# A decoder block with retrieved experts on one core: where the second block's mixer ends, and where a third tile's expert search lies

## The edit

Block 1's steps are laid over the slots up to pair 58 of tile 1, where before they ended at pair 44; block 2's steps begin there and still end at pair 44 of tile 3. The top-k of tile 2 had all its 36 parts in tile 1; now 18 lie there, and 18 in pairs 1 to 18 of tile 2. The 36 parts for tile 3 follow in pairs 21 to 58 of tile 2 (before: 36 in pairs 16 to 57). The normalisation of tile 2's gates is done in two halves of four heads, and ScalarE waits for each.

```diff
         TOP_EACH, BLOCK_END = 9, 44
+        ENDS = (0, 58, BLOCK_END, BLOCK_END)
         GATES = ((3, 0, 1, 1), (11, 0, 2, 2), (20, 0, 4, 2), (40, 0, 6, 2),
-                 (62, 1, 0, 2), (65, 1, 2, 2), (74, 1, 4, 2), (84, 1, 6, 2))
+                 (62, 1, 0, 2), (65, 1, 2, 2), (74, 1, 4, 2), (84, 1, 6, 2),
+                 (2 * PP - 2, 2, 0, 4), (2 * PP + 22, 2, 4, 4))
...
             for i in range(1, TT - 1):
-                if i % NT == 1:
+                if i == 1:
+                    due = min(p - 43, N_PARTS // 2)
+                elif i == 2:
+                    due = min(p, N_PARTS // 2) if p <= 20 else N_PARTS // 2 + (p - 20) * N_PARTS // 38
+                elif i % NT == 1:
                     due = p - 33 if p < BLOCK_END else 10 + (p - BLOCK_END + 1) * 13 // 8
                 else:
                     due = (p - 15) * N_PARTS // 42
-                parts_at[i][p] = max(0, min(due, N_PARTS)) - sum(parts_at[i][:p])
+                parts_at[i][p] = max(0, min(due, N_PARTS * 3 // 2 if i == 2 else N_PARTS)) - sum(parts_at[i][:p])
...
         for b in range(1, NB):
-            lo = N_REST - 3 if b == 1 else NT * (b - 1) * PP - PP + BLOCK_END
-            hi = NT * b * PP - PP + BLOCK_END
+            lo = N_REST - 3 if b == 1 else NT * (b - 1) * PP - PP + ENDS[b - 1]
+            hi = NT * b * PP - PP + ENDS[b]
...
-                    elif i > 1 and p == 0:
-                        act.wait_ge(gate_step, 3 * i + 24)
+                    elif i == 2 and p % 32 == 0:
+                        act.wait_ge(gate_step, 30 + 3 * (p // 32))
+                    elif i > 2 and p == 0:
+                        act.wait_ge(gate_step, 3 * i + 27)
...
-                        if 1 < i + 1 < TT and p == PP - 2:
+                        if 2 < i + 1 < TT and p == PP - 2:
                             gates(i + 1, 0, PH)
...
-                    n = i + 7 if i > 1 else 0 if (i, first) == (0, 0) else [g[1:3] for g in GATES].index((i, first)) + 1
+                    n = i + 8 if i > 2 else 0 if (i, first) == (0, 0) else [g[1:3] for g in GATES].index((i, first)) + 1
...
-                    if 1 < i + 1 < TT:
+                    if 2 < i + 1 < TT:
                         gates(i + 1, 0, PH)
```

## The program it belongs to

```python
def reference(x, norm_mix_w, w_in, ..., norm_final_w):
    h = x
    xn = rmsnorm(h, norm_mix_w[l])
    h = h + hybrid_mixer(xn, w_in[l], ..., w_out[l])      # causal attention + mLSTM, in order of tokens
    hn = rmsnorm(h, norm_ffn_w[l])
    h = h + peer(hn, peer_w_query[l], peer_keys1[l], peer_keys2[l], peer_u[l], peer_v[l])
    return rmsnorm(h, norm_final_w)

def peer(xn, w_query, keys1, keys2, expert_u, expert_v):
    q = (xt @ w_query).reshape(T, PEER_HEADS, 2, PEER_HALF)
    s1 = jnp.einsum('thd,hkd->thk', q[:, :, 0], keys1)
    s2 = jnp.einsum('thd,hkd->thk', q[:, :, 1], keys2)
    v1, i1 = lax.top_k(s1, PEER_TOPK)                     # 16 of 128, 8 heads
    v2, i2 = lax.top_k(s2, PEER_TOPK)
    cand = (v1[..., :, None] + v2[..., None, :]).reshape(T, PEER_HEADS, 256)
    top_s, top_c = lax.top_k(cand, PEER_TOPK)
    e_idx = ...                                           # from i1, i2 and top_c
    gate = jax.nn.softmax(top_s, axis=-1)
    ...
        u = expert_u[ic]
        act = jax.nn.gelu(jnp.einsum('ckd,cd->ck', u, xc))
        return jnp.einsum('ck,ckd->cd', gc * act, expert_v[ic])
```

## Baseline

| what | value |
|---|---|
| median of three runs | 3249.53 us |
| profiled execution | 3243.34 us |
| its span | 3241.2 us |
| TensorE matmul busy | 2583.2 us (80%) |
| VectorE busy | 2073.1 us (64%) |
| ScalarE busy | 1127.0 us (35%) |
| GpSimd busy | 1204.6 us (37%) |
| DMA | 1259.44 MB, mean 389 GB/s |
| of that, the gathers' queue | 1073.81 MB |
| chain that ended last | DMA 40%, TensorE 35%, VectorE 9% |

### One profiled run, no edit

One profiled execution on the slowest core, in us unless ns is written; L12 is line 12 of the kernel. 1 busy time (PEld: TensorE's weight loads), 2 busy tenths in 40 slices (PEclk: granted clock), 3 DMA queues, 4 the chain that ended last, 5 costly groups with the idle time before them and its releaser, 6 DMA issues.

```text
span 3241.2 us, 40454 instructions
## 1 busy us (share of the span) xinstructions
PE 2583.2 (80%) x14564; PEld 1312.7 (41%) x14564; DVE 2073.1 (64%) x4803; ACT 1127.0 (35%) x3546; POOL 1204.6 (37%) x1048
## 2 busy tenths in 40 slices
PE   8998988998898788997887777998787555555555
PEld 6776544555364244553454233455353111111111
DVE  2324769777458888764448898775447857765454
ACT  2212345342323653332323473334222332232222
POOL 0002334333334453343334465333333444444443
PEclk9999999999999899999898999999898777777777
DMA  4465999999999999999999999999999999999997
GB/s 155 134 193 231 411 414 395 414 418 417 397 414 418 410 421 417 417 418 418 416 414 397 416 403 420 416 418 417 417 415 414 406 422 421 418 419 417 419 421 329
DMA packets 220328, 1259.44 MB, mean 389 GB/s; under 512 B 24289, under 2 KB 28385, under 8 KB 89057
## 3 DMA queue, kind: packets, MB, share of 16 engines
q0 software_dynamic: 147456, 1073.81, 80.3%
q1 hardware_dynamic: 65168, 162.61, 13.6%
q10 hardware_dynamic: 7504, 20.45, 1.6%
HBM read 1251.01 MB, written 5.77 MB: 388 GB/s over the span
## 4 chain that ended last, share of the span: by engine, by line
DMA 40%; PE 35%; DVE 9%; issue 6%; ACT 6%; POOL 3%; SPq 0%; DVEq 0%; POOLq 0%; ACTq 0%
DMA rowsb<-uv,e_idx 37%; PE yacc L991 13%; PE mixp L631 8%; DVE rowsb L1849 4%; POOL rowsb L1064 3%; PE mixp L656 3%; DMA wt<-w_query_ 2%; PE mixp L730 2%; ACT diag L1383 2%; ACT wg L1378 2%; PE mixp L643 1%; PE yacc L631 1%; DVE area L1493 1%; PE mixp L668 1%; ACT gmt L1364 1%
## 5 line engine op out<-in xcount | busy, mean ns | idle before, releaser
L1064 POOL DMA_INDIRECT rowsb<-uv,e_idx x1024 | 1200.4, 1172 | 2011.2 <-PE yacc L991 1575.0
L1849 DVE CUSTOM_DVE_ANT_0 rowsb<-rowsb,hnrow 128x1024 f32<-128x1024 f32 x1024 | 1242.1, 1223 | 835.9 <-DMA rowsb<-uv,e_idx 834.1
L991 PE MATMUL yacc<-rowsb,diag 64*64 64x512 f32 x8192 | 1192.3, 705 | 604.3 <-ACT diag L1383 590.3
L991 PEld LDWEIGHTS yacc<-rowsb,diag 64*64 64x64 f32 x8192 | 294.0, 148 | 1329.5 <-ACT diag L1383 907.5
L1364 ACT ACTIVATE gmt<-dots 128x2 f32<-128x2 f32 x512 | 104.1, 203 | 1564.0 <-DVE dots L1849 1563.2
L631 PE MATMUL mixp<-area,wt 128*128 128x256 f32 x2112 | 489.4, 386 | 1.3 <-DMA wt<-w_feat 1.3
L631 PEld LDWEIGHTS mixp<-area,wt 128*128 128x128 f32 x2112 | 393.9, 191 | 130.6 <-issue 80.7
L1383 ACT ACTIVATE diag<-ident,wg 128x64 f32<-128x64 f32 x1024 | 300.3, 340 | 16.7
L1378 ACT ACTIVATE wg<-gmt,gate 128x1 f32<-128x1 f32 x1024 | 245.5, 286 | 17.7
L656 PE MATMUL mixp<-area,wt 128*128 128x256 f32 x960 | 226.7, 390 | 6.8 <-DMA wt<-w_query_ 6.3
L1082 ACT ACTIVATE area<-mixp 128x512 f32<-128x512 f32 (+3 forms) x314 | 136.6, 481 | 268.3 <-PE mixp L631 151.4
(11 more groups left out here) (263 smaller groups left out, 1823.4 us busy)
## 6 DMA issues: line engine op xcount, KB each, us to landing
wt<-w_merge SPq DMA_DIRECT2D x96, 512.0 KB, 8.2
wt<-w_feat SPq DMA_DIRECT2D x80, 512.0 KB, 7.9
wt<-w_query_ SPq DMA_DIRECT2D x62, 512.0 KB, 12.1
wt<-w_tok SPq DMA_DIRECT2D x32, 512.0 KB, 11.0
rowsb<-uv,e_idx POOLq DMA_INDIRECT x1024, 13.1
wt<-w_out_ SPq DMA_DIRECT2D x24, 512.0 KB, 8.4
rowsb<-w_out_ SPq DMA_DIRECT2D x8, 512.0 KB, 4.6
area<-keysT ACTq DMA_DIRECT2D x16, 256.0 KB, 8.2
```

The source lines that it names most:

```text
L991: last = pe.matmul(yacc[at:at + HP, k % 2, c * NCH:(c + 1) * NCH], diag[r * HP:(r + 1) * HP, s, :], rowsb[r * HP:(r + 1) * HP, s, D + c * ...
L1064: pool.indirect_dma_start(rowsb[:, n % RS, :], None, uv, bass.IndirectOffsetOnAxis(ap=e_idx[:, i % 2, k:k + 1], axis=0)).then_inc(row_load ...
L1849: dve.tensor_tensor_reduce(rowsb[:, s, 0:D], rowsb[:, s, 0:D], hnrow[:, i % HR, :], 1.0, 0.0, ALU.mult, ALU.add, dots[:, s:s + 1]).then_in ...
```

## A guess before measuring

Transfers were taken to bound the kernel: block 1 gives back 4 to 7 us, block 2's attention loses 14 to 18 us, of which perhaps 5 are hidden. Net some 4 us slower: 3253 us, range 3233 to 3274.

## Timing with the edit

Change in run time: +0.42%.

The changed kernel has a median of 3261.49 us (3260.45 to 3267.43, six runs) against 3248.99 us before: a ratio of 1.0042, 95% interval 1.0031 to 1.0053. It is 12.5 us slower.

What follows compares the result with a forecast made beforehand.

Steps and rivals of the forecast that it cites:

- Transfers bound the kernel, so a change can only fill or dig holes: From the first gather on, transfers at about 418 GB/s bound the kernel; the change moves no byte less.
- Block 2's attention meets top-k, and a pair then needs 5.9 us of VectorE against 5.0 of transfers: In block 2's attention, about one top-k part per pair makes 14 to 18 us of holes over 16 to 20 pairs.
- the estimate had 1.8: VectorE time for the scans of a pair in block 2's attention, put at roughly 1.8 us.
- 5 us that rows in flight should hide: Of 14 to 18 us of holes in block 2's attention, rows already in flight hide perhaps 5 us.
- Dense steps as the reason that the attention can't be stretched: Block 2 has 108 steps that aren't small for 110 usable slots instead of 124, so nearly every pair takes one.
- Thinning block 1 gives back 4 to 7 us: Block 1 going from 97 to 111 slots closes holes in its transfers and gains some 4 to 7 us.
- The hole at 500 to 540 us: In block 1's attention the rate falls to 380 and 372 GB/s, costing 1.8 and 2.2 us against 418.
- the dip at 860 us: Near block 1's end the rate dips to 345 GB/s, costing 3.5 us.
- The reading that holes appear where VectorE is full: Transfers lose rate where VectorE is full, as in block 1's attention, busy 19.5 of 20 us.
- The rival that forecast 3238 us: Block 2's attention still fits under the transfers and block 1's holes close for nothing; chance of over 0.3% faster 0.24.
- The most likely single outcome: The whole kernel's time stays within 0.3% of before, chance 0.42.

## Looking back

### Why the direction was right and the size was not

The main cause: the change lays 13 parts of top-k on the 16 pairs that hold block 2's scans, where before none lay. A pair with both takes VectorE 6.5 us in the mean (5.3 to 7.5) against 4.6 to 4.95 us without a part, while its transfers need 5.0 us, and so the transfers run dry. With the blocks placed as changed and the 54 parts of that tile moved to pairs without a scan the kernel took 3249.19 us, a ratio to before of 1.0004 (0.9994 to 1.0014), against 1.0042 with the change. With the parts placed as changed and the blocks left as before it took 3266.64 us, 1.0054 (1.0037 to 1.0071). So the slowdown came with the parts on the scans, and neither with the move of the blocks nor with the dense block 2.

- **Transfers bound the kernel, so a change can only fill or dig holes: right.** Gathered bytes and weights are the same, and the loss is 20 us of missing rate in tile 2 (395 against 416 GB/s over 400 us).
- **Block 2's attention meets top-k, and a pair then needs 5.9 us of VectorE against 5.0 of transfers: right in mechanism, with terms that partly cancel.** One scan and the operation behind it take 1.75 and 0.96 us for 768 columns, 1.47 and 0.82 for 640, so 2.3 to 2.7 us a pair where the estimate had 1.8; a pair with a part came to 6.5 us. Against that 13 pairs met a part, not 16 to 20. Less 5 us that rows in flight should hide, a guess without a row behind it, the forecast loss was 9 to 13 us. It fits: the 16 scans spread over 96.5 us where their pairs' transfers need 80, and of the 16 us over, 11 show as missing transfers, so about 5 were hidden. Not forecast were the 7.5 us right behind the attention, where VectorE stood 5.9 us for a product of TensorE. Moving the parts off the scans removed nearly all of both and shortened tile 2 by 12.8 us.
- **Dense steps as the reason that the attention can't be stretched: not the cause.** With the steps exactly as before, in 124 usable pairs, the parts placed as changed (14 on scans) made the kernel 19.7 us slower. Before, the attention already took one scan a pair, its last eleven scans 4.5 to 5.1 us apart; it fitted because no part lay there.
- **Thinning block 1 gives back 4 to 7 us: this step failed.** No gain shows. Tile 0 ran at 409 GB/s before and after, tile 1 at 413 and 411, and with the parts moved out of the way the whole change still only equals the kernel before. (A gain of a few us isn't excluded: with the parts placed as changed the ratio to before is 1.0042 with the blocks moved and 1.0054 without, in intervals that overlap.) The hole at 500 to 540 us (380 and 372 GB/s, 4.0 us against 418) did close: those windows then ran at 421 and 418. But one opened at 540 to 560 us, 271 GB/s, which is 7.0 us; and the dip at 860 us, 345 GB/s, came again at 900 us with 328. The reading that holes appear where VectorE is full was too narrow, for in that new hole it is busy only 13.3 of 20 us.

It was so before the change as well: of the 7.5 us that the forecast counted in block 1, only 1.8 lay in a window with VectorE full (19.5 of 20 us, 380 GB/s). In that at 372 GB/s it was busy 16.1 us and in that at 345 GB/s 13.3 us. In the first of these it stood 3.3 us waiting for the same product of TensorE that it waits 5.6 us for in the new hole; right ahead of the second it stood 5.1 us for a square root from ScalarE, and 5.1 us again in the changed kernel. The first two lines are of the kernel before, the third of the changed one (us in total, times, longest):

```profile
DVE area L1526 <- PE mixp L821: 3.3, 1, 3.3
DVE ssq L1724 <- ACT ssq L1322: 5.1, 1, 5.1
...
DVE area L1534 <- PE mixp L827: 5.6, 1, 5.6
```

Thinner steps didn't shorten these waits. That the waits make these holes is read from the traces and wasn't tried.

The rival that forecast 3238 us had a sum amiss: that is 11.5 us under before, while these holes were counted as 7.5 us, which gives 3242 us.

What VectorE waits for in the new hole at 540 us, in the chain of the changed kernel from 535 us on (start, length, what):

```profile
536.12 1.28 ACT L1365
537.41 0.23 ACT gate L1365
537.66 1.28 ACT L1370
...
540.34 3.32 PE yacc L997 x16
543.67 3.59 PE mixp L827 x16
547.28 0.42 DVE area L1534
```

An exponential for the gates of tile 0's last experts stands between two gelus, with a table load of 1.28 us on either side. Right behind it the end of block 1's attention makes VectorE wait 5.6 us for TensorE's products for the mLSTM's gates, while the next dot products stand behind that wait in the same queue. In the changed kernel the two come one after the other; before, the wait ended at 527 us and the exponential came at 542 us. That this succession makes the hole deeper is read from the chain alone and wasn't tried.

The forecast was 4 us slower and 12.5 us were measured. Without the gain of 4 to 7 us from block 1, its loss of 9 to 13 us would have been the forecast, and that range holds the 12.5. Some luck is in this: attention and the stretch behind it miss 18.5 us in a pair of profiled executions that lie 18 us apart, where the medians lie 12.5 apart. The most likely single outcome was put within 0.3%, with 0.34 for slower by more; at 0.42% it came out on the slower side.

### What to carry to other kernels

When the transfers bound a kernel and other work is laid between their steps, add up each engine's time pair by pair, not per tile: here the same 317 us of VectorE work in a tile cost 12.8 us more or less by which pairs it stood in. Before counting a hole as something to win back, look at whether an engine is full in it or stands waiting: here thinning the work closed a hole of the first kind (380 to 421 GB/s) and only moved those of the second.

### What the hardware showed that was not expected

A scan of 128x768 takes 1.75 us where the elementwise operation behind it takes 0.96 us on as many elements, and per element it costs about twice what a dot product does (1.75 us for 768 columns against 1.22 us for 1024). The Trainium skill's page "DVE: opcode table, instruction layouts, handler registers and perf-mode slots", section "6. Datapath and trigger behaviour", says that the built-in scan feeds its result back to an earlier stage and runs at half throughput; the ratio of 1.8 here nearly agrees.

A lost stretch isn't made up afterwards: behind the window at 271 GB/s the next four of 20 us run at 418, 420, 414 and 416 GB/s, and behind the last hole of block 2's attention at 419, 412, 419 and 416, the level of other stretches and not above it. The best 20 us window of the changed kernel reached 423. The Trainium skill's page "DMA: Bandwidth & Descriptors", section "Anatomy of one DMA — SWDGE (gpsimd) path", fits the moving of data at 436 GB/s. By that figure, an estimate, at most 4% over 418 GB/s was left to catch up with, and this case's trace shows about 1%.
